# Ten raw and three rounded weight buffers in an expert stage that had nine and four

## The diff under test

One line differs. The 13 buffers stay the same 13 areas in sum.

```diff
-RAW, HIGH = 9, 4
+RAW, HIGH = 10, 3
```

## What the kernel has to compute

```python
def expert_block(args):
    xi, e = args                                  # 128 gathered tokens, expert e
    a = jnp.einsum('cd,df->cf', xi, w_gate[e])    # 1024 x 512
    b = jnp.einsum('cd,df->cf', xi, w_up[e])      # 1024 x 512
    return jnp.einsum('cf,fd->cd', jax.nn.silu(a) * b, w_down[e])   # 512 x 1024
```

## Baseline

| what | value |
| --- | --- |
| median of 3 runs | 2380.5 us (2377.09 to 2380.65) |
| the profiled execution's own time | 2377.39 us |
| its span in the trace | 2375.6 us |
| mean granted TensorE clock | 0.948 of full speed |
| busy: TensorE, weight load, VectorE, ScalarE, GpSimd | 90%, 68%, 52%, 34%, 11% |
| chain that ended last, TensorE's share | 88% |
| first and last start of the rounded copies | 859.6 and 2315.9 us |

### One profiled run, no edit

How to read it: one execution, slowest core, us unless ns; L and a number is a source line. 1 busy time by engine, 2 the same in 40 slices (tenths; PEclk the granted TensorE clock), 3 DMA queues, 4 the chain that set the end, 5 groups by cost and what they waited for, 6 DMA issues and landing times.

```text
span 2375.6 us, 25634 instructions
## 1 busy us (share of the span) xinstructions
PE 2141.1 (90%) x10487; PEld 1604.0 (68%) x10487; DVE 1230.3 (52%) x1630; ACT 818.0 (34%) x1030; POOL 266.3 (11%) x222
## 2 busy tenths in 40 slices
PE   1899989999999969999849999999999996799992
PEld 0587555488886448888627855647888844688881
DVE  0386455322222448888655844532232234788883
ACT  1123533100000127887532155221000011587881
POOL 2133020100000021000031411001000000110002
PEclk9899989999999959999969999999999996799996
DMA  7226440221134269999551337011121133699984
GB/s 264 107 71 226 149 151 1 74 87 71 36 107 160 99 235 370 415 409 412 212 217 36 109 116 240 10 71 54 62 81 72 40 146 142 226 414 415 411 356 151
DMA packets 113912, 417.13 MB, mean 176 GB/s; under 512 B 7801, under 2 KB 9961, under 8 KB 89089
## 3 DMA queue, kind: packets, MB, share of 16 engines
q1 hardware_dynamic: 89088, 329.27, 36.5%
q0 software_dynamic: 19920, 68.31, 7.6%
q10 hardware_dynamic: 4784, 17.87, 1.8%
HBM read 378.89 MB, written 36.54 MB: 175 GB/s over the span
## 4 chain that ended last, share of the span: by engine, by line
PE 88%; DVE 5%; DMA 3%; ACT 1%; issue 1%; SPq 0%; PEldq 0%; POOL 0%; DVEq 0%; ACTq 0%; POOLq 0%
PE ps L655 76%; PE ps L773 3%; PE ps L785 2%; PE ps L666 2%; PE ps L1039 1%; DMA ring_lo<-in_w_mod_dram 1%; PE ps L1050 1%; DMA work<-y_dram,slots_u 1%; DVE work L1627 1%; PE ps L774 1%; DVE work L1902 1%; DVE work L1904 1%; DVE work L1905 1%; SPq L448 0%; DMA work<-h_dram,slots_u 0%
## 5 line engine op out<-in xcount | busy, mean ns | idle before, releaser
L1859 DVE TENSOR_TENSOR expert_low<-ring_lo,expert_high 128x2048 fp32r<-128x2048 f32 x172 | 386.2, 2285 | 2.9 <-ACT expert_high L1392 2.9
L1392 ACT ACTIVATE expert_high<-ring_lo 128x2048 fp32r<-128x2048 f32 x172 | 326.3, 1914 | 108.0 <-PE ps L655 88.4
L655 PE MATMUL ps<-ring_lo,hT 128*128 128x512 f32 (+1 forms) x800 | 315.8, 552 | 12.5 <-ACT hT L1206 12.3
L655 PEld LDWEIGHTS ps<-ring_lo,hT 128*128 128x128 f32 x800 | 150.3, 191 | 160.3 <-issue 156.6
L655 PE MATMUL ps<-expert_high,x_high 128*128 128x512 f32 x512 | 207.6, 405 | 9.6 <-DVE expert_low L1859 9.6
L655 PE MATMUL ps<-branch,ring_lo 128*128 128x320 f32 x768 | 214.4, 432 | 0.0
L655 PE MATMUL ps<-expert_high,x_low 128*128 128x512 f32 x512 | 202.2, 395 | 0.0
L1341 ACT ACTIVATE work<-ps 128x640 f32<-128x640 f32 x48 | 33.8, 704 | 485.5 <-PE ps L655 485.4
L655 PE MATMUL ps<-expert_low,x_high 128*128 128x512 f32 x512 | 200.9, 392 | 0.0
L655 PE MATMUL ps<-h_hi,w_hi 128*128 128x320 f32 x768 | 186.2, 324 | 2.6 <-issue 2.6
L655 PEld LDWEIGHTS ps<-branch,ring_lo 128*128 128x128 f32 x768 | 143.5, 190 | 53.3
(11 more groups left out here) (272 smaller groups left out, 3283.4 us busy)
## 6 DMA issues: line engine op xcount, KB each, us to landing
ring_lo<-in_w_up_dram SPq DMA_DIRECT2D x64, 1024.0 KB, 7.9
ring_lo<-in_w_gate_dram SPq DMA_DIRECT2D x54, 1024.0 KB, 7.6
ring_lo<-in_w_down_dram SPq DMA_DIRECT2D x54, 1024.0 KB, 8.1
ring_lo<-in_w_in_dram SPq DMA_DIRECT2D x26, 2048.0 KB, 8.3
ring_lo<-in_w_mod_dram SPq DMA_DIRECT2D x24, 2048.0 KB, 13.6
y_dram<-branch ACTq DMA_DIRECT2D x32, 512.0 KB, 8.3
work<-in_w_down_dram SPq DMA_DIRECT2D x10, 1024.0 KB, 7.9
work<-in_w_gate_dram SPq DMA_DIRECT2D x10, 1024.0 KB, 8.4
```

The costliest lines, as they stand in the source:

```text
L655: return pe.matmul(out, lhsT, rhs, start=(k == 0), stop=(k == n - 1))
L1392: A(e_high[n % HIGH], e_raw[n % RAW], ACT.Copy).then_inc(ec_a.sem, 1)
L1859: TT(out=e_low[n % RAW], in0=e_raw[n % RAW], in1=e_high[n % HIGH].bitcast(F32), op=ALU.subtract).then_inc(el_v.sem, 1)
```

## A guess before measuring

TensorE was taken to bound the expert stage. Two stalls per expert, 30 x (0.57 + 0.16) = 22 us, with nothing for the tenth raw buffer, gave 2402 us, range 2391 to 2411; slower had 0.91.

## Measured

The edit cost 1.6% of the run time.

The changed kernel takes 2416.12 us (median of 4 runs, 2413.51 to 2418.38) against 2378.8 us before (its median of now four runs): a ratio of 1.0157, with a 95% interval from 1.0141 to 1.0173. It is slower by 37 us.

What follows compares the result with a forecast made beforehand.

Steps and rivals of the forecast that it cites:

- TensorE sets the pace: Expert stage: TensorE is busy for all of a 100 us stretch, so it bounds the time where the change acts.
- the lead of the subtractions: VectorE makes remainders HIGH-1 pieces ahead of TensorE: three before, two after, so x_low and the hidden product can delay one.
- Both stalls: TensorE waits for a remainder behind x_low, 0.57 us, and for one behind the hidden product's multiplication, 0.16 us, perhaps hidden.
- the 30 times of the forecast: Both stalls recur with almost every expert, 15 times in each of two layers.
- the price of a pair of stalls: Per expert, 0.57 us behind x_low plus 0.16 us behind the hidden product; 30 pairs make 22 us.
- the lateness: Remainders end at 1003.61 for a matmul at 1003.14, and at 1011.76 for a product at 1011.70.
- about 0.1 us of signalling: Estimated delay between a remainder's end and TensorE's start, included in each stall of 0.57 and 0.16 us.
- I give it nothing: Tenth raw buffer: loads are issued one product earlier, but TensorE isn't waiting for loads in the expert stage; no gain counted.
- VectorE's idle time would let the chain re-time itself: Rival: VectorE, idle 1.20 us before x_low, starts rounds earlier, tenth buffer evens out loads; 2379 us; within 0.2% given 0.06.

## Review

### Why the prediction was right in kind and too small

The main cause: for each weight piece VectorE subtracts the rounded part and so makes the remainder without which TensorE can't start the piece's product. One rounded buffer less shortens VectorE's lead over TensorE from three weight pieces to two. x_low, the remainder of the next expert's tokens, then stands, in VectorE's program order, ahead of a remainder that TensorE needs at once. An expert's cycle grew from 17.86 to 18.87 us, and the 28 regular cycles are 28 us of the 37. With all thirteen buffers as before and only the lead cut to two, the kernel took 2411.6 us against 2378.8; with the changed buffers and that one remainder subtracted ahead of x_low, 2393.0.

The prediction was slower, by 22 us, to 2402 us, in a range from 2391 to 2411; the measured 2416.1 us lies above it. Point by point:

- That TensorE sets the pace and that the lead of the subtractions is what counts held. Both stalls stood where they were forecast, before down 1 (the second half of w_down) and before gate 1 (the second half of w_gate), and they recurred with nearly every expert. TensorE waited 28 times before down 1, and once in each layer, at its start, the late remainder was that of the second expert's first product: the 30 times of the forecast.
- The step that failed is the price of a pair of stalls: 0.73 us in the forecast, 1.00 us measured, so 30 pairs at that price are 30 us and not 22. Three of its terms were too small. The first is the lateness: the forecast took a third of three subtractions in a row (2.23 us) and half of two (4.49 us) for one. One takes 2.28 to 2.30 us, and the next begins before it ends. Read so, the trace of before has the two remainders 0.52 and 0.10 us past their due time, not 0.47 and 0.06; in the changed kernel it was 0.52 and 0.11. The second is "about 0.1 us of signalling", given without a row: from the end of the subtraction to TensorE's first matmul it was 0.14 us before down 1 and 0.15 before gate 1. The third is the restart, put at nothing: after the stop before down 1 the second matmul came 0.31 instead of 0.23 us later. For the pair these are 0.10, 0.09 and 0.08 us, the 0.27 that was missing.
- "I give it nothing" for the tenth raw buffer was wrong by 2.7 us. TensorE doesn't wait for weight loads inside the stage, but a megabyte more stood in the load queue when layer 0's first row gather was issued: 8.26 us instead of 5.54 to its use. With the tenth buffer taken back, the wait at that gather was 6.6 us, against 6.8 before; with it, 9.5 and 9.8 us in two kernels. By the Trainium skill (DMA: Bandwidth & Descriptors, "Queues, rings and completion order") each DMA engine takes turns between the queues that have work. The longer gather fits that; no run here tells sharing from waiting behind.
- About 5 us more of the stages lie outside the 28 regular cycles. The second expert's first product came 1.18 and 1.11 us later in the two layers: the forecast took the first expert to be like the others. The last expert lost 0.7 and 1.0 us, which the forecast left out: the shorter lead put the last subtraction ahead of the hidden values' remainder. The rest, some 1.3 us, stays open.
- That VectorE's idle time would let the chain re-time itself was rightly held unlikely. VectorE's wait before x_low even grew, from 1.20 to 1.44 us: the start of x_low hangs on ScalarE and on TensorE's products, so each stall moves it too.

Two stories that the result alone would allow are ruled out as main causes. It isn't the tenth raw buffer: nine raw and three rounded buffers took 2410.1 us with the same cycle of 18.87. It isn't the copies' wait for a free rounded buffer: with four rounded buffers and the short lead the same wait of 0.50 us stood before down 1. The Trainium skill (Perfetto Trace Analysis, "Optimization Strategy") says that a gap repeating on the engine that should be saturated can mean too few buffers. Here the gap came with the missing buffer, but the buffer itself wasn't what was waited for: the order of one engine's work was, and subtracting the remainder ahead of x_low removed 28 of 32 waits with the buffers left as they were.

### What to carry to other kernels

When a constant sets both a number of buffers and how far an engine runs ahead, price the lead first: list what else stands in that engine's program order between two pieces, and check at each place if the piece behind it is still in time. If a buffer must go, look for an order in which the piece due soonest comes before work that is due later; here one swap gave back 23 of 37 us. When reading lateness off a timeline, take the length of one instruction, not a share of several in a row. A deeper prefetch can still delay another transfer at the start of a stage, even where the stage itself never waits for loads.

### What was not expected of the hardware

A stop of TensorE for VectorE costs more than the lateness of the data: 0.14 to 0.15 us from the end of the subtraction to the first matmul, and, before down 1, 0.08 us more until the matmuls follow each other at 0.23 us again. At the second expert's first product of layer 0, after a longer wait, the first of the two was 0.10 us (907.74 to 907.84). Two subtractions in a row take 4.48 to 4.49 us, though one takes 2.28 to 2.29: the second begins about 0.08 us before the first has ended. The profile's waits show only 0.50 of the 0.74 us that a stop before down 1 cost, and nothing of the 0.26 us behind the transposes; start-to-start times show both.
